# The down projection of a feed-forward block as one level of Strassen's seven products, with the weight sums on GpSimd

## The chip, the cores and the metric

The kernel runs on one core of a Trainium2 chip. The metric is the device time of one execution in microseconds (us); lower is better. TensorE (PE in the rows) does the matrix products, VectorE (DVE), ScalarE (ACT) and GpSimd (POOL) the elementwise work, and SyncE (SP) issues the loads and stores. All five run their own instruction streams in order and wait for one another through semaphores.

## The reference

One decoder layer over 512 tokens of width 1024. Three parallel mixers (a convolution module, sparse attention, a state-space scan) are followed by a feed-forward block, which is all that matters here:

```
h = rms_norm(x, norm_ffn_g[i])
f = causal_dwconv(h @ w_up[i], ffn_conv_w[i], ffn_conv_b[i])
fa, fg = jnp.split(f, 2, axis=-1)
x = x + (jax.nn.silu(fg) * fa) @ w_down[i]
```

Inputs and output are float32. `w_up` is 1024 x 5632 and `w_down` is 2816 x 1024, so the down projection multiplies a 512 x 2816 matrix g by a 2816 x 1024 matrix.

## The kernel before

**Products in three terms.** To keep float32 accuracy each operand of a large product is split in two: a high part, rounded to the matmul's input form (ACT copies it, `ACT.Copy`), and a low part, what is left (DVE subtracts). `product` then issues three matmuls for each pair of 128x128 stationary tile and 128x512 moving tile: high by high, high by low and low by high.

**Staging of the weights.** SP loads a chunk of 1 MB as 128 x 2048 numbers into one of two slots of `w_raw`; ACT writes `w_hi`, DVE writes `w_lo` (`part_lo`), PE multiplies. SP loads chunk c when `w_lo` of chunk c - 2 is made; ACT splits chunk c when PE is through with chunk c - 2 (`split_hi` waits on `acc_step`).

**The up projection** is a loop over 22 chunks (`NF`), two in each turn. A chunk gives two PSUM banks, the gate and the value of 128 channels. ACT moves a bank to `f` with the first tap of the 3-tap convolution, DVE adds the other two taps (`scalar_tensor_tensor`, reading the bank), ACT takes the SiLU, DVE multiplies gate and value to `gg`, ACT makes `g_hi` and DVE `g_lo`. So the activations g are ready as 22 tiles of 128 channels by 512 tokens.

**The down projection** is a loop over 11 chunks of two channel tiles each. For every chunk PE goes over 4 token tiles by 2 column halves, which are the 8 PSUM banks, and issues 2 x 3 matmuls into each: 48 matmuls of 512 columns for a chunk, 528 in all. All 8 banks accumulate until the last chunk. Then DVE adds each bank to the residual `x2` into `y_out` and SP stores it. The two loops that feed it are one line each:

```
for c in range(DN0 + 1, len(CHUNKS)):
    split_hi(c)
...
for c in range(DN0 + 1, len(CHUNKS)):
    part_lo(dve, c, w_lo_ready)
```

GpSimd has no instruction in either projection. Earlier it works on the convolution (`u_acc`, line 776), on the state-space scan (`xd`, `xskip`, `xdd`, lines 803 to 808) and on the second norm (`x2n`, line 821), while DVE makes `w_lo` (line 607), normalises `k_tok` (line 1259) and adds banks to the residual (line 1430). The prediction uses those stretches for its prices.

Of the kernel before, what the change touches and what calls it, by code (L numbers as in the profile page):

```python
# [15 lines left out]
P = 128  # L16
# [324 lines left out]
for j in range(NF // 2):  # L341
    STEP[("chunk", DN0 + j)] = STEP0 + 2 * NF + j + 1
# [18 lines left out]
DOWN_BANK = [7, 4, 5, 6] + FFN_BANK  # L361
# [5 lines left out]
def build(nc, x, rel_bias, norm_mix_g, w_in, conv_dw_w, conv_dw_b, conv_ln_g, conv_ln_b, q_norm_g,  # L367
# [6 lines left out]
    with ExitStack() as ctx:  # L374
# [30 lines left out]
        wlo = at("w_lo", [P, NSLOT, 2048], F32R)  # L405
        hhi = at("h_hi", [P, KD, SEQ], F32R)
# [66 lines left out]
        ghi = at("g_hi", [P, NF, SEQ], F32R, mix0)  # L473
        glo = at("g_lo", [P, NF, SEQ], F32R, mix0 + NF * SEQ * 4)
        ffn = mix0 + 2 * NF * SEQ * 4
        fbuf = at("f", [P, 4, SEQ], F32, ffn)
        sg = at("sg", [P, 2, SEQ], F32, ffn + 8 * K)
        gg = at("gg", [P, 2, SEQ], F32, ffn + 12 * K)
        y_out = at("y_out", [P, 8, 512], F32, ffn)
        assert max(top[0], ffn + 16 * K) <= nc.sbuf_usable_end  # L480
# [30 lines left out]
        def sem(name):  # L511
            return ctx.enter_context(nc.semaphore(name))
# [45 lines left out]
        y_ready = sem("y_ready")  # L558
# [41 lines left out]

        def part_lo(eng, c, ready):
# [10 lines left out]
        def _(sp):  # L612
            def load(c):
# [20 lines left out]
                elif what == "down":  # L634
                    dst = slot.rearrange("p (k n) -> p k n", k=2)
                    for k in range(2):
                        r = P * (2 * i + k)
                        sp.dma_start(dst[:, k], w_down[r:r + P, :]).then_inc(done, 16)
# [72 lines left out]
            with sp.Fori(0, NF // 2 - 1) as n:  # L711

                for s in range(2):
# [3 lines left out]
                    for v, c0 in enumerate((D_FF, 0)):  # L717
                        src = w_up[:, bass.ds(n * (2 * P) + (c0 + P * (2 + s)), P)]
                        sp.dma_start(dst[:, :, v], src.rearrange("(k p) n -> p k n", p=P))\
                            .then_inc(w_landed[c % NSLOT], 16)  # L720
            for c in range(DN0, len(CHUNKS)):
                load(c)
            for t in range(NT):
                for half in range(2):
                    sp.wait_ge(y_ready, 2 * t + half + 1)
                    sp.dma_start(out[P * t:P * t + P, 512 * half:512 * half + 512],
                                 y_out[:, 2 * t + half, :]).then_inc(s_yout, 16)
# [4 lines left out]
        def _(pool):  # L732
# [25 lines left out]
            for s in PLAN:  # L758
# [64 lines left out]
                elif k == "lnn":  # L823
                    pool.wait_ge(lnv_ready, s[1] + 1)
                    inverse_root(lnr[:, s[1]:s[1] + 1], mv[:, s[1], 1:2], lnr_ready)

        @block.scalar
        def _(act):
# [249 lines left out]
            with act.Fori(0, NF // 2) as n:  # L1078
                for s in range(2):

                    c = UP0 + s + 1
                    act.wait_ge(w_landed[c % NSLOT], n * 32 + 32 * (c // NSLOT + 1))
                    if s == 0:
                        act.wait_ge(acc_step, n * 4 + STEP0)
                    else:
                        act.wait_ge(acc_step, n * 4 + STEP0 + 2)
                    act.activation(whi[:, c % NSLOT, :], wraw[:, c % NSLOT, :], ACT.Copy)\  # L1087
                        .then_inc(w_hi_ready, 1)


                    act.wait_ge(gg_ready, n * 2 + (s + 1))
                    for v in range(2):
                        act.wait_ge(acc_step, n * 4 + STEP0 + 2 * s + v + 1)
                        tile = n * 2 + (s + (NF if v == 0 else 0))
# [4 lines left out]
                            .then_inc(f_ready, 1)  # L1099

                    act.wait_ge(drained[FFN_BANK[2 * s]], n + (ROUND0[2 * s] + 1))
                    act.activation(sg[:, s, :], fbuf[:, 2 * s, :], ACT.Silu).then_inc(sg_ready, 1)
                    act.wait_ge(gg_ready, n * 2 + (s + 2))
                    act.activation(ghi[:, bass.ds(n * 2 + s, 1), :],
                                   gg[:, s:s + 1, :], ACT.Copy).then_inc(ghi_ready, 1)
            for c in range(DN0 + 1, len(CHUNKS)):
                split_hi(c)
# [3 lines left out]
        def _(dve):  # L1111
# [323 lines left out]
            with dve.Fori(0, NF // 2) as n:  # L1435
                for s in range(2):

# [4 lines left out]
                        .then_inc(w_lo_ready, 1)  # L1442

                    for v in range(2):
                        dve.wait_ge(f_ready, n * 4 + (2 * s + v + 1))
                        tile = n * 2 + (s + (NF if v == 0 else 0))
                        for i in range(1, FK):
# [8 lines left out]
                            else:  # L1456
                                ins.then_inc(drained[FFN_BANK[2 * s + v]], 1)
                    dve.wait_ge(sg_ready, n * 2 + (s + 1))

                    dve.wait_ge(drained[FFN_BANK[2 * s + 1]], n + (ROUND0[2 * s + 1] + 1))  # L1460
                    dve.wait_ge(glo_ready, n * 2 + (s + 1))
                    dve.tensor_tensor(gg[:, s, :], fbuf[:, 2 * s + 1, :], sg[:, s, :], ALU.mult)\
                        .then_inc(gg_ready, 1)
                    dve.wait_ge(ghi_ready, n * 2 + (s + 1))
                    jj = n * 2 + s
                    dve.tensor_tensor(glo[:, bass.ds(jj, 1), :], gg[:, s:s + 1, :],
                                      ghi[:, bass.ds(jj, 1), :].bitcast(F32), ALU.subtract)\
                        .then_inc(glo_ready, 1)
            for c in range(DN0 + 1, len(CHUNKS)):
                part_lo(dve, c, w_lo_ready)  # L1470
            for t in range(NT):
                for half in range(2):
                    i = 2 * t + half
                    dve.wait_ge(acc_step, STEP[("chunk", len(CHUNKS) - 2)] + i + 1)
                    dve.tensor_tensor(y_out[:, i, :], bank[DOWN_BANK[i]][:, :],
                                      x2[:, t, 512 * half:512 * half + 512], ALU.add)\
                        .then_inc(y_ready, 1)
# [3 lines left out]
        def _(pe):  # L1481
# [321 lines left out]
            for j in range(NF // 2):  # L1803
                c = DN0 + j
                pe.wait_ge(w_lo_ready, c + 1)

                pe.wait_ge(glo_ready, 2 * j + 3)
                w_h, w_l = (w[:, c % NSLOT, :].rearrange("p (k n) -> p k n", k=2)
                            for w in (whi, wlo))
                for t in range(NT):  # L1810
                    q = slice(P * t, P * t + P)
                    for half in range(2):
                        f = slice(512 * half, 512 * half + 512)
                        b = DOWN_BANK[2 * t + half]
                        if j == 0:

                            pe.wait_ge(drained[b], DRAINS[b] + (NF // 2 if b < 4 else 0))
                        ins = product(bank[b][:, :],
                                      [(ghi[:, 2 * j + kk, q], glo[:, 2 * j + kk, q],
                                        w_h[:, kk, f], w_l[:, kk, f]) for kk in range(2)],  # L1820
                                      first=j == 0, last=j == NF // 2 - 1)
                        if j == NF // 2 - 1 or (t, half) == (NT - 1, 1):
                            ins.then_inc(acc_step, 1)
# [20 lines left out]
```

## Time and profile before

| | |
|---|---|
| time, median of 3 runs (lowest to highest) | 743.92 us (742.28 to 743.94) |
| the profiled execution: time / span from first to last instruction | 740.51 us / 738.4 us |
| busy share of the span: PE, DVE, ACT, POOL | 97%, 62%, 47%, 20% |
| granted TensorE clock over the span | 1.00 |
| moved by DMA | 69.48 MB |

The span of the profiled execution is 2.1 us shorter than its time, and that time is 3.4 us below the median of the three runs. A busy share is an average over stages; an engine that is not the bottleneck may idle at no cost.

### The profile page before, as it was taken

Reading aid. Unit: us, or ns where it says so; the run is one execution under the profiler, and the core shown is the slowest. Engines: PE = TensorE matmul, PEld = TensorE weight load, DVE = VectorE, ACT = ScalarE, POOL = GpSimd, SP = SyncE. Lnnn points to the kernel's source line nnn. Section 1 sums busy time; section 2 is a strip of 40 time slices with the busy share of each in tenths; the row PEclk is TensorE's granted clock in tenths of the full one; section 3 lists DMA queues with packets and bytes.
Section 4 is the critical chain, followed back from the end, with each engine's and each line's share of the span. In section 5 each row is a group of like instructions: output and inputs, shape, how many; then the busy total and the mean of one; then the engine's idle time right before and its main releaser. Section 6 shows DMA issues by size and latency. Waiting matters only on the chain.

```text
span 738.4 us, 9646 instructions
## 1 busy us (share of the span) xinstructions
PE 715.6 (97%) x3490; PEld 577.0 (78%) x3494; DVE 458.5 (62%) x696; ACT 350.6 (47%) x532; POOL 145.5 (20%) x114
## 2 busy tenths in 40 slices
PE   4999999999999997999999999999999999999998
PEld 3777887667667786888898888888888888888886
DVE  5379989987998736666666556566565655221222
ACT  6353664989778484533464344434434433122120
POOL 2000569925555103333400000000000000000000
PEclk9999999999999999999999999999999999999999
DMA  8731314221111331212403432442442332313302
GB/s 251 232 105 58 114 61 112 81 91 58 57 58 58 105 125 57 87 57 59 110 27 93 114 96 74 114 112 61 111 114 73 97 114 105 123 59 112 114 1 114
DMA packets 78048, 69.48 MB, mean 94 GB/s; under 512 B 5815, under 2 KB 64535, under 8 KB 78015
## 3 DMA queue, kind: packets, MB, share of 16 engines
q1 hardware_dynamic: 77871, 68.51, 30.1%
q8 instruction: 21, 0.34, 0.2%
q10 hardware_dynamic: 144, 0.52, 0.2%
q14 instruction: 12, 0.10, 0.0%
HBM read 66.91 MB, written 2.12 MB: 93 GB/s over the span
## 4 chain that ended last, share of the span: by engine, by line
PE 85%; ACT 6%; DVE 5%; issue 2%; DMA 1%; SPq 0%; POOL 0%; DVEq 0%; ACTq 0%
PE bank L1487 74%; PE bank L1493 3%; PE bank L1507 2%; DMA w_raw<-in_w_in 1%; ACT w_hi L850 1%; PE bank L1695 1%; DVE u_acc L597 1%; PE bank L1747 1%; PE bank L1671 1%; PE bank L1721 1%; DVE w_lo L607 1%; ACT tapped L1045 1%; DVE xbcT L1295 1%; PE bank L1646 1%; ACT prob L968 1%
## 5 line engine op out<-in xcount | busy, mean ns | idle before, releaser
L1487 PE MATMUL bank<-h_hi,w_hi 128*128 128x512 f32 (+1 forms) x496 | 192.9, 389 | 0.0
L1487 PE MATMUL bank<-h_lo,w_hi 128*128 128x512 f32 (+1 forms) x496 | 189.9, 383 | 0.0
L1487 PE MATMUL bank<-h_hi,w_lo 128*128 128x512 f32 (+1 forms) x496 | 189.8, 383 | 0.0
L607 DVE TENSOR_TENSOR w_lo<-w_raw,w_hi 128x2048 fp32r<-128x2048 f32 x34 | 79.1, 2328 | 85.5 <-ACT w_hi L850 85.4
L1487 PEld LDWEIGHTS bank<-h_hi,w_hi 128*128 128x128 f32 x496 | 93.2, 188 | 25.4 <-issue 7.8
L1487 PEld LDWEIGHTS bank<-h_hi,w_lo 128*128 128x128 f32 x496 | 93.2, 188 | 18.6
L1487 PEld LDWEIGHTS bank<-h_lo,w_hi 128*128 128x128 f32 x496 | 93.3, 188 | 17.3
L850 ACT ACTIVATE w_hi<-w_raw 128x2048 fp32r<-128x2048 f32 x34 | 65.0, 1911 | 80.5 <-PE bank L1487 77.8
L776 POOL TENSOR_TENSOR u_acc<-tapped,u_acc 128x511 f32<-128x511 f32 (+29 forms) x60 | 90.1, 1502 | 46.1 <-ACT tapped L1045 43.0
L1448 DVE SCALAR_TENSOR_TENSOR f<-bank,prm,f 128x511 f32<-128x511 f32 x88 | 65.8, 747 | 51.3 <-ACT f L1095 44.9
L1095 ACT ACTIVATE f<-bank,prm 128x512 f32<-128x512 f32 x44 | 33.8, 769 | 95.3 <-PE bank L1487 95.3
L1487 PE MATMUL bank<-w_hi,g_hi 128*128 128x512 f32 x176 | 68.5, 389 | 0.0
L1487 PE MATMUL bank<-w_lo,g_hi 128*128 128x512 f32 x176 | 68.5, 389 | 0.0
L1487 PE MATMUL bank<-w_hi,g_lo 128*128 128x512 f32 x176 | 68.5, 389 | 0.0
L1440 DVE TENSOR_TENSOR w_lo<-w_raw,w_hi 128x2048 fp32r<-128x2048 f32 x22 | 50.4, 2292 | 23.1 <-ACT w_hi L1087 23.1
L597 DVE SCALAR_TENSOR_TENSOR u_acc<-u_in,prm,u_acc 128x511 f32<-128x511 f32 (+29 forms) x60 | 51.9, 877 | 0.8
L1487 PE MATMUL bank<-w_hi,h_hi 128*128 128x512 f32 x128 | 51.2, 400 | 0.0
L1045 ACT ACTIVATE tapped<-u_in,prm 128x511 f32<-128x511 f32 (+29 forms) x60 | 40.2, 703 | 21.4 <-POOL u_acc L776 15.5
L1487 PE MATMUL bank<-w_hi,h_lo 128*128 128x512 f32 x128 | 50.0, 390 | 0.0
L1487 PE MATMUL bank<-w_lo,h_hi 128*128 128x512 f32 x128 | 49.9, 390 | 0.0
L756 POOL TENSOR_TENSOR stats<-stats 128x1 f32<-128x1 f32 (+1 forms) x24 | 23.1, 967 | 108.0 <-DVE stats L1362 47.0
L1087 ACT ACTIVATE w_hi<-w_raw 128x2048 fp32r<-128x2048 f32 x22 | 41.8, 1902 | 0.0
(225 smaller groups left out, 1016.7 us busy)
## 6 DMA issues: line engine op xcount, KB each, us to landing
w_raw<-in_w_up SPq DMA_DIRECT2D x44, 512.0 KB, 4.6
w_raw<-in_w_in SPq DMA_DIRECT2D x34, 512.0 KB, 4.6
w_raw<-in_w_down SPq DMA_DIRECT2D x22, 512.0 KB, 4.2
w_raw<-in_w_out SPq DMA_DIRECT2D x12, 512.0 KB, 4.5
x_in<-in_x SPq DMA_DIRECT2D x4, 512.0 KB, 6.8
tbias<-distance_table SPq DMA_DIRECT2D x1, 2048.0 KB, 8.1
x<-in_x SPq DMA_DIRECT2D x4, 512.0 KB, 7.5
out_x<-y_out SPq DMA_DIRECT2D x8, 256.0 KB, 2.0
```

The source lines that it names most:

```text
L597: eng.scalar_tensor_tensor(out=u_acc[:, j, i:], in0=u_in[:, j, 0:SEQ - i], scalar=w, in1=u_acc[:, j, i:], op0=ALU.mult, op1=ALU.add).then_ ...
L607: eng.tensor_tensor(wlo[:, slot, cols], wraw[:, slot, cols], whi[:, slot, cols].bitcast(F32), ALU.subtract).then_inc(ready, 1)
L756: pool.tensor_tensor(out_, in_, half_neg[:, 0:n], ALU.pow).then_inc(ready, 1)
L776: pool.tensor_tensor(u_acc[:, j, i:], tapped[j][:, i % 4, 0:SEQ - i], u_acc[:, j, i:], ALU.add).then_inc(dw_taps[j], 1)
L850: act.activation(whi[:, c % NSLOT, :], wraw[:, c % NSLOT, :], ACT.Copy)\
L1045: act.activation(tapped[j][:, i % 4, 0:SEQ - i], u_in[:, j, 0:SEQ - i], ACT.Copy, scale=prm[:, c:c + 1]).then_inc(dwp_ready, 1)
L1087: act.activation(whi[:, c % NSLOT, :], wraw[:, c % NSLOT, :], ACT.Copy)\
L1095: act.activation(fbuf[:, 2 * s + v, :], bank[FFN_BANK[2 * s + v]][:, :], ACT.Identity, bias=prm[:, bass.ds(tile + R_FB, 1)], scale=prm[:, ...
L1440: dve.tensor_tensor(wlo[:, c % NSLOT, :], wraw[:, c % NSLOT, :], whi[:, c % NSLOT, :].bitcast(F32), ALU.subtract)\
L1448: ins = dve.scalar_tensor_tensor(out=fbuf[:, 2 * s + v, i:], in0=bank[FFN_BANK[2 * s + v]][:, 0:SEQ - i], scalar=prm[:, bass.ds(tile + (R_ ...
L1487: ins = pe.matmul(o, a, b, start=first and i == 0 and q == 0, stop=last and i == n - 1 and q == 2)
L1493: return pe.transpose(o, in_, ident[0:n, 0:n])
```

## The change

The channel tiles are taken in 11 pairs, tile j with tile j + 11, and Strassen's scheme is used on the 2 x 2 blocks that a pair makes: token halves of 256 on the side of g (A11, A21 from tile j, A12, A22 from tile j + 11) and column halves of 512 on the side of the weights (B11, B12, B21, B22). Seven products of sums take the place of eight plain ones. Seven sums of 256 x 512 would need 14 PSUM banks, and there are 8, so the 11 pairs are gone through twice: a first pass for four of the sums (m6, m2, m4, m1: 8 banks) and a second for three (m5, m3, m7: 6 banks). The step p runs from 0 to 21 (`ND`), and p = 11 to 21 is the second pass.

* PE issues 4 x 2 x 3 = 24 matmuls in each step of the first pass and 18 in each of the second; the last two steps are issued together.
* The weights are loaded twice (1 MB for a step of the first pass, 0.75 MB in the second) into a ring of four raw buffers. POOL makes the sums of weight blocks in place (`weight_sums`): 1024 + 512 columns for a step of the first pass, 512 + 512 in the second. Then ACT and DVE split them into a ring of three high and low buffers.
* DVE makes the sums of activation blocks (`parts_sum`), ACT and DVE split these (`parts_hi`, `parts_lo`) into a ring of five. The first four steps are prepared inside the up loop.
* The seven sums are combined into `x2` while the second pass runs and at its end: 18 adds on DVE (`add_to`), four copies of banks on ACT (`kept`), four adds on POOL.
* The up loop takes its chunks in the order of the pairs (0, 11, 1, 12, ...), keeps g unsplit in `g_raw`, and no longer makes `g_hi` and `g_lo`.

```diff
-CHUNKS += [("up", j) for j in range(NF)]
+NP2 = NF // 2
+CHUNKS += [("up", j // 2 + NP2 * (j % 2)) for j in range(NF)]
 DN0 = len(CHUNKS)
-CHUNKS += [("down", j) for j in range(NF // 2)]
+ND = 2 * NP2
+NRAW, NHI, NPART, AHEAD = 4, 3, 5, 4
...
+FIRST = (("m6", 1, 0), ("m2", 0, 2), ("m4", 2, 3), ("m1", 3, 1))
+SECOND = (("m5", 2, 0), ("m3", 0, 2), ("m7", 1, 1))
...
+            def load_down(p):
+
+                if p == 0:
+                    sp.wait_ge(w_lo_ready, DN0 - 1)
+                elif p == 2:
+                    sp.wait_ge(w_lo_ready, DN0)
+                elif p == 3:
+                    sp.wait_ge(acc_step, STEP0 + 2 * NF)
+                elif p >= NRAW:
+                    sp.wait_ge(w_lo_ready, DN0 + p - NRAW + 1)
...
+            def weight_sums(p):
+                pool.wait_ge(d_landed[p % NRAW], 32 * (p // NRAW + 1))
+                w = draw[p % NRAW]
+                if p < NP2:
+                    w = w.rearrange("p (k n) -> p k n", k=4)
+                    pool.tensor_tensor(w[:, 1::2, :], w[:, 1::2, :],
+                                       w[:, 0:1, :].to_broadcast([P, 2, 512]), ALU.add)\
+                        .then_inc(w_sum_ready, 1)
+                    pool.tensor_tensor(w[:, 2, :], w[:, 0, :], w[:, 2, :], ALU.subtract)\
+                        .then_inc(w_sum_ready, 1)
+                else:
+                    w = w[:, 0:1536].rearrange("p (k n) -> p k n", k=3)
+                    pool.tensor_tensor(w[:, 0, :], w[:, 0, :], w[:, 2, :], ALU.subtract)\
+                        .then_inc(w_sum_ready, 1)
+                    pool.tensor_tensor(w[:, 1, :], w[:, 1, :], w[:, 2, :], ALU.add)\
+                        .then_inc(w_sum_ready, 1)
...
-            for c in range(DN0 + 1, len(CHUNKS)):
-                split_hi(c)
+            def down_hi(p):
+
+                act.wait_ge(w_sum_ready, 2 * p + 2)
+                if p in (1, 2):
+                    act.wait_ge(acc_step, STEP0 + 2 * NF)
+                else:
+                    act.wait_ge(pair_done, p - NHI + 1)
+                act.activation(dhi[p % NHI][:, 0:width(p)], draw[p % NRAW][:, 0:width(p)], ACT.Copy)\
+                    .then_inc(w_hi_ready, 1)
...
-            for c in range(DN0 + 1, len(CHUNKS)):
-                part_lo(dve, c, w_lo_ready)
...
+            for p in range(2, ND):
+                if p == NP2 + 1:
+                    for t in range(2):
+                        dve.wait_ge(m_done, t + 1)
+                        add_to(2 + t, 1, bank[PAIR_BANK[0][t]][:, :], ALU.add)
+                down_lo(p)
+                if p + 2 < ND:
+                    parts_lo(p + 2)
+                if p + 3 < ND:
+                    parts_sum(p + 3)
...
+            for p in range(NP2):
+                pair_ready(p)
+                for m, (_, w_col, g_col) in enumerate(FIRST):
+                    for t in range(2):
+                        if p == 0:
+                            b = PAIR_BANK[m][t]
+                            pe.wait_ge(drained[b], DRAINS[b] + (NP2 if b < 4 else 0))
+                        ins = part_product(p, m, w_col, g_col, t, p == 0, p == NP2 - 1)
```

POOL's stream ended with the second norm before the up projection; these are its last rows before the change.

```order
L821 TENSOR_TENSOR x2n<-x_113,gf_row 128x512 x4
L756 TENSOR_TENSOR stats<-stats 128x1 x4
L374 UNCONDITIONAL_BRANCH
```

After those rows the changed kernel goes on with two additions for each of the 22 steps; these are the ones of the first three (`w_raw` and `down_raw` are the raw buffers of the ring).

```order
L876 TENSOR_TENSOR w_raw<-w_raw 128x2x512
L879 TENSOR_TENSOR w_raw<-w_raw 128x512
L876 TENSOR_TENSOR down_raw_124<-down_raw_124 128x2x512
L879 TENSOR_TENSOR down_raw_124<-down_raw_124 128x512
L876 TENSOR_TENSOR w_raw<-w_raw 128x2x512
L879 TENSOR_TENSOR w_raw<-w_raw 128x512
```

What is new is that POOL stands between the landing of the weights and ACT's copy in every step, with every operand in SBUF.

DVE's stream in the down projection before was ten subtractions in one row, then the eight final adds.

```order
L607 TENSOR_TENSOR w_lo<-w_raw,w_hi 128x2048 x10
L1475 TENSOR_TENSOR y_out<-bank,x_113 128x512 x8
L374 UNCONDITIONAL_BRANCH
```

In the changed kernel one step of the first pass (p = 5, buffers by their numbers) is five rows: the low part of the weights, the low parts of the activation sums of step 7 (768 and 256 columns), and the sums of step 8.

```order
L1611 TENSOR_TENSOR down_lo_127<-down_raw_124,down_hi_126 128x2048
L1640 TENSOR_TENSOR g_parts<-g_sum_120,g_parts 128x768
L1643 TENSOR_TENSOR g_parts<-g_raw,g_parts 128x256
L1624 TENSOR_TENSOR g_sum_119<-g_raw 128x256
L1626 TENSOR_TENSOR g_sum_119<-g_raw 128x512
```

One subtraction for 48 matmuls has become five operations for 24, all of them `TENSOR_TENSOR` with both inputs in SBUF. In the second pass the five are 1536, 512, 256, 256 and 256 columns wide, for 18 matmuls.

## Rows read from the trace of the kernel before

**Rows 1.** Chain that ended last from 590 us: start us, length us, what.
```profile
589.78 145.53 PE bank L1487 x642
...
735.33 0.69 DVE y_out L1475
```

**Rows 2.** Stages: from:to, length, busy us PE, PEld, DVE, ACT, POOL; clock, DMA, GB/s.
```profile
0.00:15.00 15.00, 5.19 (x29) 4.37 (x30) 6.10 (x10) 9.26 (x15) 5.27 (x16) 1.00 0.91 265
...
500.00:615.60 115.60, 115.60 (x512) 95.75 (x511) 70.24 (x74) 46.66 (x53) 0.00 (x0) 1.00 0.33 94
615.60:735.30 119.70, 119.69 (x529) 98.80 (x527) 30.63 (x21) 20.98 (x13) 0.00 (x0) 1.00 0.24 89
735.30:738.40 3.10, 0.00 (x0) 0.00 (x0) 0.69 (x1) 0.00 (x0) 0.00 (x0) 1.00 0.43 169
```

**Rows 3.** Timeline of PE at the first down-projection matmuls: start us, length us, instruction.
```profile
615.45 0.39 PE L1487 MATMUL bank<-w_hi,g_hi 128*128 128x512 f32 x1
615.68 0.39 PE L1487 MATMUL bank<-w_lo,g_hi 128*128 128x512 f32 x1
```

**Rows 4.** Groups by line, down projection: instruction xcount | busy us, mean ns | idle before, releaser.
```profile
L1487 PE MATMUL bank<-w_hi,g_hi 128*128 128x512 f32 x176 | 68.5, 389 | 0.0
...
L607 DVE TENSOR_TENSOR w_lo<-w_raw,w_hi 128x2048 fp32r<-128x2048 f32 x10 | 22.9, 2292 | 74.2 <-ACT w_hi L850 74.2
L850 ACT ACTIVATE w_hi<-w_raw 128x2048 fp32r<-128x2048 f32 x10 | 19.1, 1915 | 76.6 <-PE bank L1487 76.6
...
L1104 ACT ACTIVATE g_hi<-gg 128x512 f32 x1 | 0.6, 633 | 2.1 <-DVE gg L1462 2.1
```

**Rows 5.** Timeline of POOL and DVE at 117 us, in the convolution's stretch.
```profile
117.35 4.15 POOL L776 TENSOR_TENSOR u_acc<-tapped,u_acc 128x502 f32<-128x502 f32 x1
...
117.09 0.68 DVE L1259 TENSOR_TENSOR k_tok<-k_tok,stats 128x512 f32<-128x512 f32 x1
117.69 2.28 DVE L607 TENSOR_TENSOR w_lo<-w_raw,w_hi 128x2048 fp32r<-128x2048 f32 x1
119.89 0.68 DVE L1259 TENSOR_TENSOR k_tok<-k_tok,stats 128x512 f32<-128x512 f32 x1
```

**Rows 6.** Timeline of POOL and DVE at 281 us, in the state-space scan.
```profile
281.03 1.04 POOL L805 TENSOR_TENSOR xskip<-xs_tok,stats 128x512 f32<-128x512 f32 x1
282.04 3.09 POOL L808 TENSOR_TENSOR xdd<-xd,stats 128x512 f32<-128x512 f32 x1
...
280.94 0.68 DVE L1430 TENSOR_TENSOR x<-bank,x 128x512 f32<-128x512 f32 x1
281.53 2.69 DVE L607 TENSOR_TENSOR w_lo<-w_raw,w_hi 128x2048 fp32r<-128x2048 f32 x1
```

**Rows 7.** POOL groups by line with shapes apart, then POOL's timeline at 356 us.
```profile
L776 POOL TENSOR_TENSOR u_acc<-tapped,u_acc 128x494 f32<-128x494 f32 x2 | 6.0, 3014 | 0.2
...
L776 POOL TENSOR_TENSOR u_acc<-tapped,u_acc 128x490 f32<-128x490 f32 x2 | 2.1, 1050 | 0.5 <-ACT tapped L1045 0.4
...
356.83 1.29 POOL L821 TENSOR_TENSOR x2n<-x,gf_row 128x512 f32<-128x512 f32 x1 [1.21 <-DVE x L1430]
```

**Rows 8.** Timeline of ACT and DVE after the last up product; then the weights' DMA issues.
```profile
615.80 0.78 ACT L1095 ACTIVATE f<-bank,prm 128x512 f32<-128x512 f32 x1 [4.34 <-PE bank L1487]
...
616.72 1.64 DVE L1448 SCALAR_TENSOR_TENSOR f<-bank,prm,f 128x511 f32<-128x511 f32 x2 [2.05 <-ACT f L1095]
...
w_raw<-in_w_down SPq DMA_DIRECT2D x22, 512.0 KB, 4.2
```

**Rows 9.** Timeline of PE around its longest pause after the start.
```profile
291.63 0.39 PE L1487 MATMUL bank<-w_hi,att_lo 128*128 128x512 f32 x1
294.45 1.06 PE L1493 MATMUL bank<-ident,u_tok 128*128 128x128 f32 x8 [2.42 <-DVE state L1358]
...
295.58 0.39 PE L1487 MATMUL bank<-w_lo,att_hi 128*128 128x512 f32 x1
295.81 0.39 PE L1487 MATMUL bank<-w_hi,att_lo 128*128 128x512 f32 x1
```

More of the change, by code:

```diff
@@ new lines, in up_two @@
+                    if pair and s == 0:
+                        p = n + (-1)
+                        act.wait_ge(g_sum_ready, n * 2)
+                        hi = part[:, bass.ds(p, 1), 0, :]
+                        act.activation(hi[:, :, 0:768], gsum[0][:, :].unsqueeze(1), ACT.Copy)\
+                            .then_inc(ghi_ready, 1)
+                        act.activation(hi[:, :, 768:1024], g_raw[:, bass.ds(n + (NP2 - 1), 1), 256:512],
+                                       ACT.Copy).then_inc(ghi_ready, 1)
@@ new lines, in _ @@
+            up_two(0)
+            with act.Fori(1, AHEAD + 1) as n:
+                up_two(n, pair=True)
+            with act.Fori(AHEAD + 1, NP2 - 1) as n:
+                up_two(n)
+            up_two(NP2 - 1, last=True)
+            for p in range(2, ND):
+                down_hi(p)
+                if AHEAD <= p + 2 < ND:
+                    parts_hi(p + 2)
+                if p == NP2 + 1:
+                    for n, b in enumerate(PAIR_BANK[1] + PAIR_BANK[2]):
+                        act.wait_ge(m_done, 2 + n + 1)
+                        act.activation(kept[:, n, :], bank[b][:, :], ACT.Copy).then_inc(m_kept, 1)
@@ L1434, in _, with up_two @@
             dve.sem_inc(glo_ready, 1)
-            with dve.Fori(0, NF // 2) as n:
+            def up_two(n, pair=False, last=False):
                 for s in range(2):
@@ new lines, in _, with add_to @@
+            added, n_added = {}, [0]
+            def add_to(t, half, term, op):
+                if (t, half) in added:
+                    dve.wait_ge(x_added, added[(t, half)])
+                n_added[0] += 1
+                added[(t, half)] = n_added[0]
+                c = x2[:, t, 512 * half:512 * half + 512]
+                dve.tensor_tensor(c, c, term, op).then_inc(x_added, 1)
+            up_two(0)
+            with dve.Fori(1, AHEAD + 1) as n:
+                up_two(n, pair=True)
@@ new lines, in _ @@
+            for t in range(2):
+                dve.wait_ge(m_done, 8 + t + 1)
+                add_to(t, 0, bank[PAIR_BANK[0][t]][:, :], ALU.subtract)
+            for t in range(2):
+                add_to(t, 1, bank[PAIR_BANK[0][t]][:, :], ALU.add)
+            for t in range(2):
+                dve.wait_ge(m_done, 10 + t + 1)
+                add_to(t, 1, bank[PAIR_BANK[1][t]][:, :], ALU.add)
+            for t in range(2):
+                add_to(2 + t, 1, bank[PAIR_BANK[1][t]][:, :], ALU.add)
@@ L1480, in _ @@
+            for t in range(2):
+                dve.wait_ge(m_done, 12 + t + 1)
+                add_to(t, 0, bank[PAIR_BANK[2][t]][:, :], ALU.add)
         @block.tensor
@@ new lines, in part_product, with pair_ready @@
+            def part_product(p, m, w_col, g_col, t, first, last):
+                g_hi, g_lo = parts_of(p)
+                q = slice(256 * g_col + P * t, 256 * g_col + P * t + P)
+                f = slice(512 * w_col, 512 * w_col + 512)
+                return product(bank[PAIR_BANK[m][t]][:, :],
+                               [(g_hi[:, q], g_lo[:, q], dhi[p % NHI][:, f], dlo[p % NHI][:, f])],
+                               first=first, last=last)
+            def pair_ready(p):
+                pe.wait_ge(w_lo_ready, DN0 + p + 1)
+                pe.wait_ge(glo_ready, 2 * p + 3)
```

259 lines of the change are left out of this document (191 added, 68 removed).

## The prediction

> **What bounds the kernel now.** First the chain of waits, the view that follows the end back to what held it up: from 590 us on it is one unbroken run of matmuls, then the last add [rows 1]. Then the stages: in the last up chunks and in the whole down projection PE is busy all the time, at a granted clock of 1.00, DVE for 61% of the one and 26% of the other, POOL not at all [rows 2]. So here time is PE's work, and a matmul taken away is time gained as long as PE stays fed. The price of a matmul is the distance of two starts, not the length shown: 0.23 us [rows 3], exactly 119.7 us / 528 = 0.2267 us, where the row's mean of 389 ns counts the overlap twice [rows 2 to 4].
>
> **What the change removes.** 11 steps of 24 matmuls and 11 of 18 are 462 instead of 528: 66 fewer, 66 x 0.2267 = **15.0 us** off PE, which then needs 104.7 us: 5.44 us for a step of the first pass, 4.08 us in the second. The page "TensorE: Matmul & The Clock Gate" of the Trainium skill (section "Wait — 56ns, not 53.3ns?") puts back-to-back matmuls of 512 columns 215.7 ns apart at full clock; by that the gain would be 14.2 us. The rows here say 226.7 ns, and I go by them.
>
> **What it adds, engine by engine.** On DVE, instructions queued behind one another start 0.60 us apart at 512 columns (117.09 to 117.69) and 2.20 us at 2048 (117.69 to 119.89) [rows 5], so 1.04 ns a column; from that line I estimate 1.67 us at 1536, 0.87 at 768 and 0.33 at 256. A step of the first pass is 2.20 + 0.87 + 0.33 + 0.33 + 0.60 = 4.33 us, of the second 1.67 + 0.60 + 3 x 0.33 = 3.26 us. ACT copies 2048 columns in 1.92 us and 512 in 0.63 [rows 4]; by the line between them a step is 1.92 + 0.85 + 0.42 = 3.2 us, then 2.5 us. The loads are 1.05 MB in 5.44 us, 193 GB/s, and DMA has moved 265 GB/s here [rows 2]. POOL has not made these sums before. The nearest rows are its additions and products of 512 columns or a little less: 1.04 us (`xskip`), 1.05 us (490 columns of `u_acc`), 1.29 us (`x2n`, two whole operands) [rows 6, 7]. I call the price of 512 columns u, bound it by 1.04 and 1.29 and take 1.15, since the weight sums read two long operands as `u_acc` and `x2n` do. A step is 3u = 3.45 us, then 2u = 2.3 us. Every engine by itself fits below PE's 5.44 and 4.08 us.
>
> **What is not hidden: POOL and DVE take turns.** Read rows 6 as a pair. POOL's `xdd` starts at 282.04 and takes 3.09 us for work that `xskip`, of the same size, did in 1.04. DVE's `w_lo` runs from 281.53 to 284.22, and `xdd` ends 0.91 us after it: it stood still until DVE was through. The other way round, `w_lo` took 2.69 us instead of the usual 2.29 [rows 4, 6], because `xskip` still ran until 282.07 when it began. Rows 5 show it over three DVE instructions in a row: POOL's addition starts at 117.35, DVE goes through `k_tok`, `w_lo`, `k_tok` until 120.57, POOL ends at 121.50. And in rows 7 the same addition costs 1.05 us in one place and 3.01 us in another. What excludes POOL is a DVE `TENSOR_TENSOR` with both inputs in SBUF; `x<-bank,x`, with one input in PSUM, ran across `xskip` from 280.94 to 281.62 and neither was longer than usual [rows 6].
>
> All five DVE instructions of a step are of the excluding form, and so are all of POOL's. So their times add: in the first pass 4.33 + 3.45 = **7.8 us** a step against PE's 5.44, in the second 3.26 + 2.3 = 5.6 against 4.08. PE stops being the bound, and the pair DVE and POOL takes its place. ACT's copy of the weights (1.92 us) lies beside POOL's first sum of the next step (2u = 2.3 us) and costs nothing; without that cover it would add 1.9 us a step.
>
> **The sum**, from the last up product at 615.5 us, called 0:
> 1. *Until POOL first gets in: 12.4 us.* ACT splits the weights of step 1 (1.92) ahead of its last move of a bank to `f` (0.78) [rows 4, 8], for which DVE waits: 2.7. DVE: two taps 1.64 [rows 8], `w_lo` of step 1 2.20 (6.5), the gating product 0.60, sums of step 4 0.93, `w_lo` of step 2 2.20, low parts of step 4 1.20, sums of step 5 0.93: 12.4 us. The raw weights of step 3 are asked for at 0 and land at about 4.2 [rows 8], but POOL finds DVE busy without a break. The sums of steps 0 to 2 lie in the up projection's last chunks, where DVE has 39% of its time free [rows 2].
> 2. *DVE's work from there to the low weights of step 21:* weights 8 x 2.20 + 11 x 1.67 = 36.0; low parts of the activation sums 6 x 1.20 + 11 x 0.93 = 17.4; activation sums 5 x 0.93 + 11 x 0.66 = 11.9; the four adds of `kept`, both inputs in SBUF, 2.4. Together 67.7 us. The six adds from PSUM in between don't exclude POOL; they lie beside its sums (if not, 3.6 us more).
> 3. *POOL's work for steps 3 to 21:* 8 x 3 + 11 x 2 + 4 adds into `x2` = 50 units: 57.5 us (52.0 to 64.5).
> 4. *PE's last two steps,* issued together, can only start when the low weights of step 21 are there: 36 x 0.2267 = 8.2 us.
>
> That is 12.4 + 67.7 + 57.5 + 8.2 = 145.8 us from the last up product to the last matmul, against 119.7 now [rows 2]: **26.1 us longer** (20.6 at u = 1.04, 33.1 at u = 1.29). The tail stays: after the last matmul there were 3.1 us, an add and a store [rows 1, 2]; now the adds of m5 and m3 (8 x 0.60) lie beside the matmuls of m3 and m7 (2 x 2.7 us), and one add and one store follow the last product. In the up loop `g_lo` and `g_hi` of each chunk go and the sums of four steps come; DVE (61% busy) and ACT (40%) have room [rows 2]: nothing. Without that room the first four steps' 4 x 2.1 us would be added.
>
> The profiled execution took 740.5 us (span 738.4 and 2.1 around it), so it would become 766.6; the median of the runs lies 3.4 us higher, and I give the forecast there: 743.9 + 26.1 = **770 us**. The likeliest case's own range is 760 to 781: u from 1.04 to 1.29 makes 764.5 to 777.0, and some 4 us more either way are for handing over (a waiting POOL instruction ended 0.91 us after DVE, not 1.04: a little is gained each time) and for the adds from PSUM.
>
> **Rivals.**
> * *The two don't exclude each other here, and the gain comes.* Then PE is bound by 104.7 us, plus 1.1 for step 1, whose low weights come at 6.5 us while PE is through with step 0 at 5.44. That is 13.9 us less: **730 us**. For it: each engine alone fits. Against it: rows 5 to 7 show the exclusion wherever such an instruction of DVE met POOL. It decides from the point at which, of POOL's 3.45 us a step, 7.8 - 5.44 = 2.4 us run beside DVE; with part of that, the time lies between 730 and 770. Chance 9% for a gain, 2% for a time within 0.3% of now, which is about what a measurement of this kernel tells from no change.
> * *The pauses take PE's clock down.* In the forecast PE waits 2.4 us in every step. At the lower of its two levels, 1.2 instead of 2.4 GHz, a step of the first pass takes 2 x 5.44 = 10.9 us, more than 7.8, and PE is the bound again: 8 x 3.1 + 9 x 2.6 + 8.2 = 56 us on top, **826 us** if it lasted through the stage. Against it: after its pause of 2.4 us at 292 us PE went on with matmuls 0.23 us apart [rows 9]. Chance 5%. The same page of the Trainium skill (section "HAM oscillation — how this bites in real kernels") tells of a kernel whose clock fell in the wait between any two tiles; by that rule this rival would be the case, and the pause in rows 9 is the trace's answer for a single one, not for 19 in a row.
> * *POOL's sums are dearer than any row,* since 2 x 512 columns with a repeated operand have no exact row: at u = 1.5 the sum is 75 us instead of 57.5, **787 us**. Chance 5%.
>
> **How the numbers follow.** Forecast 79%, gain 9%, no change 2%, clock 5%, dearer sums 5%. The range 756 to 785 holds nearly all of the likeliest case and part of the last rival and leaves out the gain and the clock, under 2 in 10. Faster by over 0.3%: 9%. Within: 2%. Slower: 89%.
>
> **What the profile of the changed kernel would show.** If right: in the down projection PE is busy for some 72%, its waits before the first matmul of a step put down to DVE's `w_lo`; POOL's sums of 512 columns have means of 3 us and more, because their waiting is counted in; DVE's `w_lo` waits for ACT, which waits for POOL; the busy times of DVE and POOL, overlaps taken off, fill the stage; matmuls stay 0.23 us apart. The prediction is wrong if POOL's sums take near 1 us beside a busy DVE (first rival), if matmul starts lie 0.4 us apart (second), or if PE waits for a landing instead: the load of step p is asked for when the low weights of step p - 4 are made, some 4 x 7.8 us ahead in the first pass, so I hold that for hidden.

## The result and the profile after

The changed kernel takes **769.62 us** (median of 4 runs, 768.44 to 771.12), the kernel before 743.17 on the same chip (742.28 to 743.94): a ratio of 1.0357, 95% interval 1.0332 to 1.0383. It is 26.4 us slower; 26.1 us were forecast. The profiled execution took 768.44 us, with a span of 766.7.

First the engines' busy times over the whole span, from the page of the profile after:

```profile
PE 716.9 (94%) x3428; PEld 572.8 (75%) x3428; DVE 566.7 (74%) x785; ACT 380.1 (50%) x569; POOL 256.5 (33%) x162
```

A share over the span hides the stage in question. The stages of after, in the columns of [rows 2]:

```profile
500.00:615.60 115.60, 115.60 (x512) 95.79 (x511) 68.56 (x65) 41.33 (x42) 15.98 (x6) 1.00 0.34 100
615.60:680.00 64.40, 51.76 (x200) 40.65 (x199) 59.75 (x39) 24.88 (x25) 44.13 (x17) 0.89 0.41 143
680.00:755.00 75.00, 59.96 (x236) 46.02 (x235) 74.82 (x70) 30.05 (x39) 50.95 (x26) 0.93 0.35 112
```

In the up projection's last chunks nothing has changed for PE, although POOL makes its first sums there. From 680 to 755 us DVE, the fourth number, is busy for 74.82 of 75 us, where before it was busy for 26% of the stage [rows 2]; PE has idle time. DVE's own timeline has no pause at all from 620.22 to 754.83 us, so in that stretch it waits neither for ACT nor for a landing. DVE's time includes standing still while POOL has its turn, as the timeline of DVE and POOL over one and a half steps shows (start us, length us, instruction):

```profile
659.25 2.03 DVE L1640 TENSOR_TENSOR g_parts<-g_sum,g_parts 128x768 fp32r<-128x768 f32 x1
661.20 0.41 DVE L1643 TENSOR_TENSOR g_parts<-g_raw,g_parts 128x256 fp32r<-128x256 f32 x1
661.53 0.41 DVE L1624 TENSOR_TENSOR g_sum<-g_raw 128x256 f32<-128x256 f32 x1
...
662.47 2.28 DVE L1611 TENSOR_TENSOR w_lo<-w_raw,w_hi 128x2048 fp32r<-128x2048 f32 x1
664.67 3.15 DVE L1640 TENSOR_TENSOR g_parts<-g_sum,g_parts 128x768 fp32r<-128x768 f32 x1
667.75 1.50 DVE L1643 TENSOR_TENSOR g_parts<-g_raw,g_parts 128x256 fp32r<-128x256 f32 x1
669.18 0.41 DVE L1624 TENSOR_TENSOR g_sum<-g_raw 128x256 f32<-128x256 f32 x1
...
670.11 4.50 DVE L1611 TENSOR_TENSOR w_lo<-down_raw,w_hi 128x2048 fp32r<-128x2048 f32 x1
674.53 2.04 DVE L1640 TENSOR_TENSOR g_part<-g_sum,g_part 128x768 fp32r<-128x768 f32 x1
676.49 0.41 DVE L1643 TENSOR_TENSOR g_part<-g_raw,g_part 128x256 fp32r<-128x256 f32 x1
...
664.25 2.76 POOL L876 TENSOR_TENSOR down_raw<-down_raw 128x1024 f32<-128x1024 f32 x1 [3.79 <-DMA down_raw<-in_w_down]
666.96 2.01 POOL L879 TENSOR_TENSOR down_raw<-down_raw 128x512 f32<-128x512 f32 x1
669.74 2.72 POOL L876 TENSOR_TENSOR w_raw<-w_raw 128x1024 f32<-128x1024 f32 x1 [0.77 <-DMA w_raw<-in_w_down]
672.41 3.34 POOL L879 TENSOR_TENSOR w_raw<-w_raw 128x512 f32<-128x512 f32 x1
```

The same subtraction of 256 columns takes 0.41 us at 661.20 and 1.50 at 667.75; the one of 2048 takes 2.28 at 662.47 and 4.50 at 670.11. POOL's sum of 1024 columns, asked for at 664.25, gets its turn when `w_lo` is through at 664.75 and ends at 667.01; DVE's next instruction, queued since 664.67, ends only at 667.82. In these steps they go one after the other, instruction by instruction. Two steps, from `g_parts` at 661.20 to `g_part` at 676.49, take 15.29 us, 7.65 each.

The chain that ended last (start us, length us, what) was an unbroken run of matmuls before [rows 1]. After, in its last stretch:

```profile
739.61 1.69 DVE g_part L1640
741.30 1.43 DVE g_part L1643
743.40 1.67 DVE w_lo L1611
...
748.88 1.68 DVE w_lo L1611
...
750.60 4.37 PE bank L1711 x18
...
755.08 8.46 PE bank L1711 x36
763.56 0.69 DVE x L1655
```

It goes over DVE until step 19's low weights are there (748.88 to 750.56); the 18 matmuls of step 19, the 36 of the last two steps and an add follow. Step 21's low weights come at 754.83, 0.25 us ahead of the first of the 36, so DVE and PE are all but level there.

The executions differ ahead of the down projection: its first matmul starts at 615.45 us before, at 617.33 after, and up to 618.90 in the runs below, while the up projection, from its first matmul (374.50 and 376.38) on, takes 240.95 us in both kernels. So the cleanest measure is the time from that first matmul to the end of the span: 122.95 us before (738.4 less 615.45), 149.37 after (766.7 less 617.33), **26.4 us longer**.

### The profile page after: what moved, and what is told of

Same layout as the page of the kernel before. It is cut to its first block, busy times and chain, and to the rows that moved or that the text cites. A ratio compares the mean times of both kernels' runs of the same rounds, so it can differ in the third digit from the quotient of the medians.

```text
span 766.7 us, 9684 instructions
## 1 busy us (share of the span) xinstructions
PE 716.9 (94%) x3428; PEld 572.8 (75%) x3428; DVE 566.7 (74%) x785; ACT 380.1 (50%) x569; POOL 256.5 (33%) x162
## 4 chain that ended last, share of the span: by engine, by line
PE 69%; DVE 21%; ACT 7%; issue 3%; DMA 1%; POOL 0%; DVEq 0%; ACTq 0%
PE bank L1711 57%; DVE w_lo L1611 4%; PE bank L1717 4%; DVE g_parts L1640 3%; DVE g_parts L1643 2%; DVE down_lo L1611 2%; PE bank L1731 1%; ACT tapped L1120 1%; PE bank L1919 1%; DVE g_part L1640 1%; ACT w_hi L925 1%; PE bank L1971 1%; DVE u_acc L611 1%; PE bank L1895 1%; PE bank L1945 1%
## 5 line engine op out<-in xcount | busy, mean ns | idle before, releaser
L876 POOL TENSOR_TENSOR w_raw<-w_raw 128x1024 f32<-128x1024 f32 x6 | 16.2, 2699 | 223.2 <-DMA w_raw<-in_w_down 223.2
L629 DVE TENSOR_TENSOR w_lo<-w_raw,w_hi 128x2048 fp32r<-128x2048 f32 x24 | 56.2, 2342 | 11.1 <-ACT w_hi L925 11.1
L1711 PE MATMUL bank<-w_hi,g_parts 128*128 128x512 f32 x168 | 55.3, 395 | 7.7 <-DVE w_lo L1611 7.7
L1558 DVE TENSOR_TENSOR w_lo<-w_raw,w_hi 128x2048 fp32r<-128x2048 f32 x22 | 54.7, 2486 | 3.4 <-ACT w_hi L1162 3.4
L925 ACT ACTIVATE w_hi<-w_raw 128x2048 fp32r<-128x2048 f32 x24 | 45.8, 1909 | 3.6 <-DMA w_raw<-in_w_in 2.2
L1711 PE MATMUL bank<-down_hi,g_parts 128*128 128x512 f32 x84 | 33.2, 459 | 13.9 <-DVE down_lo L1611 9.7
L1711 PEld LDWEIGHTS bank<-w_hi,g_parts 128*128 128x128 f32 x168 | 31.6, 188 | 17.1 <-DVE w_lo L1611 10.6
```

The costliest lines, as they stand in the source:

```text
L629: eng.tensor_tensor(wlo[:, slot, cols], wraw[:, slot, cols], whi[:, slot, cols].bitcast(F32), ALU.subtract).then_inc(ready, 1)
L1558: dve.tensor_tensor(wlo[:, c % NSLOT, :], wraw[:, c % NSLOT, :], whi[:, c % NSLOT, :].bitcast(F32), ALU.subtract)\
L1711: ins = pe.matmul(o, a, b, start=first and i == 0 and q == 0, stop=last and i == n - 1 and q == 2)
```

## The experiments

The theory (A): POOL's additions and DVE's instructions with two SBUF inputs exclude each other, so their times add. Rivals: POOL is a new link in the chain from a landing to PE, and its latency is what costs (B); the loads, their order, or PE's clock after its waits cost (C).

| kernel | median us | ratio to before, 95% interval | first down matmul to end, us |
|---|---|---|---|
| before | 742.3 to 743.2 | 1 | 122.95 |
| changed | 769.62 | 1.0357 (1.0332 to 1.0383) | 149.37 |
| e1 no sums | 730.75 | 0.9842 (0.9777 to 0.9908) | 111.1 |
| e2 fills | 734.69 | 0.9896 (0.9840 to 0.9952) | 115.1 |
| e3 sums nobody waits for | 763.53 | 1.0284 (1.0220 to 1.0349) | 145.4 |
| e4 half the columns | 744.85 | 1.0033 (1.0014 to 1.0052) | 125.8 |
| e5 sums on DVE | 746.73 | 1.0060 (1.0041 to 1.0078) | 127.8 |
| e6 two matmuls of three | 767.31 | 1.0339 (1.0314 to 1.0364) | 147.5 |
| e7 before, with additions | 742.46 | 0.9996 (0.9981 to 1.0010) | 123.0 |

The last column comes from one profiled execution each, worked out as above.

**e1: no sums on POOL.** POOL waits for the landing and signals; the rest is as changed.

```diff
-                    pool.tensor_tensor(w[:, 1::2, :], w[:, 1::2, :], ..., ALU.add)
+                pool.sem_inc(w_sum_ready, 1)
...
-                    pool.tensor_tensor(w[:, 2, :], w[:, 0, :], w[:, 2, :], ALU.subtract)
+                pool.sem_inc(w_sum_ready, 1)
```

> The 44 additions of weight blocks on POOL are left out; POOL still waits for each landing and signals, so the weights are used unsummed and the output is not the reference's. Theory A (POOL's and DVE's instructions with two SBUF inputs exclude each other, so their times add): POOL's 62 us leave the stage, DVE's 4.33 us a step fit under PE's 5.44, PE is the bound: 743 - 14 = 729 us (726 to 734), PE over 95% busy in the down projection, DVE's 256-column operations back at 0.4 us. Theory B (the sums are a link in the chain from landing to matmul and the ring of buffers is too short for it): also faster, about 730. Theory C (the loads of twice the bytes, or PE's lower clock after its pauses, hold the stage): still over 743, with waits for landings or with slow matmuls.

Measured: 730.75 us. From the stages and the groups by line of e1:

```profile
615.60:720.00 104.40, 102.26 (x449) 83.68 (x448) 86.78 (x107) 55.54 (x63) 7.82 (x4) 1.00 0.51 169
L1631 DVE TENSOR_TENSOR g_parts<-g_raw,g_parts 128x256 fp32r<-128x256 f32 x14 | 6.9, 494 | 0.0
```

PE is the bound again and the clock stays at 1.00, with the same loads and the same DVE work. What the sums cost is the difference to the changed kernel, 38.9 us. C falls as far as the loads go: without the sums they hold nothing up. Sums free of charge would so have given some 730 us.

**e2: fills instead of sums.** From step 3 on, at the same place in the chain, POOL fills a buffer of its own, four times 1024 columns in a step of the first pass and three times in the second, and reads nothing.

```diff
-                    pool.tensor_tensor(w[:, 1::2, :], w[:, 1::2, :], ..., ALU.add)
+                for i in range(4 if p < NP2 else 3):
+                    link(pool.memset(sg[:, :, :], 0.5))
```

> In place of each step's two additions POOL fills a 1024-column buffer of its own four times (three times in the second pass), each fill after the one before is done, and signals only then; the weights are used unsummed. POOL is busy about as long as its sums would be alone (3.5 to 4 us a step) and stands at the same place of the chain, but it reads nothing from SBUF. Theory A, if it is POOL's reading that excludes DVE's second input: near the kernel without sums, 728 to 737 us. Theory A, if any POOL access to SBUF excludes it: near 770. Theory B: 760 to 772, since the link is as long as before.

Measured: 734.69 us. The groups by line of e2:

```profile
L880 POOL MEMSET sg<- 128x1024 f32 x65 | 62.2, 957 | 259.2 <-DMA w_raw<-in_w_down 251.3 <-POOL sg L880 2.8 <-DMA down_raw<-in_w_down 2.4
L1639 DVE TENSOR_TENSOR g_parts<-g_raw,g_parts 128x256 fp32r<-128x256 f32 x14 | 5.9, 418 | 0.0
```

In a step of the first pass POOL works for 3.8 us between landing and ACT, a little more than the sums take by themselves, and the kernel is still faster than before. DVE's subtraction of 256 columns is at its undisturbed 0.42 us. B falls as the cause of the loss: a link of that length costs 4.0 us against e1, not 38.9. And in the changed kernel DVE has no pause in which it would wait for the link.

**e3: additions that nobody waits for.** From step 3 on POOL adds as many columns in a buffer of its own; ACT waits for the landing alone.

```diff
-                    pool.tensor_tensor(w[:, 1::2, :], w[:, 1::2, :], ..., ALU.add)
+                    link(pool.tensor_tensor(v, v, ones[:, :].unsqueeze(1).to_broadcast([P, n, P]), ALU.add))
...
-                act.wait_ge(w_sum_ready, 2 * p + 2)
+                act.wait_ge(d_landed[p % NRAW], 32 * (p // NRAW + 1))
```

> POOL makes additions of the same sizes (1024 and 512 columns, then 512 and 512) from step 3 on, when a step's weights land, but on a buffer of its own that nobody reads; ACT splits the landed weights without waiting for POOL, so the weights are used unsummed. Theory A: the two engines still take turns; the sum loses only POOL's place in the chain: 755 to 770 us, with DVE's 256-column operations at 1 us and more. Theory B: nobody waits for POOL, 728 to 735 us.

Measured: 763.53 us. The groups by line of e3, of DVE (up to 735 us) and of POOL, and one row of POOL's timeline:

```profile
L1637 DVE TENSOR_TENSOR g_parts<-g_raw,g_parts 128x256 fp32r<-128x256 f32 x12 | 13.7, 1143 | 0.0
...
L879 POOL TENSOR_TENSOR sg<-sg,ones 128x1024 f32<-128x1024 f32 x8 | 22.3, 2787 | 256.4 <-DMA w_raw<-in_w_down 248.1 <-DMA down_raw<-in_w_down 8.1
...
735.55 12.32 POOL L879 TENSOR_TENSOR sg<-sg,ones 128x512 f32<-128x512 f32 x1 [8.58 <-DMA down_raw<-in_w_down]
```

The stage is 4.0 us shorter than in the changed kernel (145.4 after 149.4), but all the rest of the loss is there with nobody waiting: DVE's 256 columns take 1.14 us on the mean instead of 0.42. The 4.0 us are not shown to be the price of the link. The addition of the last row was ready at 735.55 and ended at 747.87, when DVE had gone through 14 more queued instructions at their undisturbed lengths and paused at 746.71; so the last six additions, this one and those behind it, cost DVE little here. e2 and e3 together separate reading from waiting, and the loss goes with reading. The page "SBUF — State Buffer" of the Trainium skill (section "Who interferes with whom") says that a DVE instruction with two SBUF inputs contends with a GpSimd instruction that reads SBUF, and not with one that only writes it; these two runs agree, with 1.14 us in the one and 0.42 in the other for the same 256 columns.

**e4: half the columns.** POOL sums 256 of each 512 columns.

```diff
+                h = slice(0, 256)
-                    pool.tensor_tensor(w[:, 2, :], w[:, 0, :], w[:, 2, :], ALU.subtract)
+                    pool.tensor_tensor(w[:, 2, h], w[:, 0, h], w[:, 2, h], ALU.subtract)
```

> POOL sums only the first 256 of each 512 columns of a weight block, at the same places and with the same waits; the other columns are used unsummed. Theory A: POOL's work for steps 3 to 21 falls from 46 units of 1.25 us to about half, 29 us less plus some fixed cost that stays: 769.6 - 27 = 742 us (738 to 748). A step of the first pass is then 4.33 + 1.95 = 6.3 us, still over PE's 5.44, so PE still waits in the first pass. Theory B: also less, by the latency alone, 1.9 us a step in the first pass and 1.25 in the second if all of it were on the path: 741 us; the two differ here only in DVE's operations, which by A are stretched by the half additions and by B are not.

Measured: 744.85 us. The stages of e4:

```profile
615.60:720.00 104.40, 93.80 (x387) 73.76 (x386) 99.63 (x98) 49.26 (x57) 61.55 (x37) 0.97 0.50 166
```

The loss is not in proportion: the first half of the columns costs 14.1 us, the second 24.8. With no sums PE is the bound and DVE has 17 us free in this stretch (86.78 of 104.40 in e1), which the first half uses up; from there on POOL's time is paid in full. That reading is argued from the two runs, not tested by itself.

**e5: the sums on DVE.** From step 3 on DVE makes the weight sums and the four adds of `kept`; POOL keeps the first three steps. The whole computation is done.

```diff
                 down_lo(p)
...
+                if p + 2 < ND:
+                    weight_sums(p + 2)
+                if p in (16, 17):
...
+                        dve.tensor_tensor(c, c, kept[:, n0 + t, :], ...)
```

> The whole computation, with the weight sums of steps 3 to 21 and POOL's four adds into the residual moved to DVE, whose price of 512 columns is 0.60 us where POOL's was 1.25; POOL keeps the sums of steps 0 to 2. Theory A: DVE is the bound alone, 4.33 + 1.73 = 6.06 us a step in the first pass and 3.26 + 1.20 = 4.46 in the second, 12.4 + 67.7 + 3.6 (adds from PSUM) + 29.4 (sums and four adds) + 8.2 = 121 us from the last up product to the last matmul, 148 in the changed kernel and 119.7 before: 742.5 + 1.6 = 744 us (739 to 750). Theory B (the link's latency counts): the sums are still a link, now 1.73 and 1.20 us long instead of 3.7 and 2.5, which would take 2.0 us off a first-pass step and 1.3 off one of the second: 769.6 - 8 x 2.0 - 11 x 1.3 = 739 us. Rival: DVE's queue, now 7 instructions a step, stands still for a landing or for ACT, over 752 us.

Measured: 746.73 us. The stages of e5, and one group:

```profile
680.00:720.00 40.00, 32.99 (x139) 25.35 (x138) 40.00 (x64) 20.00 (x26) 0.00 (x0) 1.00 0.32 104
L1640 DVE TENSOR_TENSOR down_raw<-down_raw 128x1024 f32<-128x1024 f32 x4 | 4.9, 1226 | 0.0
```

It is 23 us faster than the changed kernel, because DVE needs 1.23 us for 1024 columns where a sum on POOL puts DVE off by 2.2 us (768 columns take 3.08 us from start to start at 664.67 in the changed kernel, 0.87 undisturbed). Against before it is 0.6% slower: DVE alone is still the bound in the stretch shown, busy without a break from 680 to 720 us, while PE has 7 us free. Of the runs that do the whole work none is faster than the kernel before.

**e6: a third of PE's work taken out.** One of the three matmuls of each product of the down projection is left out of the changed kernel.

```diff
-                return product(bank[PAIR_BANK[m][t]][:, :], ...)
+                pe.matmul(o, g_hi[:, q], dhi[p % NHI][:, f], start=first, stop=False)
+                return pe.matmul(o, g_hi[:, q], dlo[p % NHI][:, f], start=False, stop=last)
```

> The changed kernel with one of the three matmuls of every product of its down projection left out (the one that multiplies the low part of the activation sums with the high part of the weights): 24 instead of 24 + 12 matmuls in the last two steps, 16 instead of 24 in a step of the first pass, 12 instead of 18 in the second; all work of POOL, DVE and ACT stays, and the result lacks those products. If DVE and POOL together are the bound, PE's third of the work is worth only what stands at the end, 12 matmuls x 0.227 = 2.7 us: 767 us against 769.6 (764 to 769). If the matmuls set the pace too, because they ran at the lower clock after the long waits (0.89 and 0.93 in the stage), the third fewer shows in every step: at 0.43 us apart a step of 24 is 10.3 us and one of 16 is 6.9, and of 24 at the mean pitch of 0.357 us seen after a long wait it is 8.6 against 5.7; with some 0.5 to 1 us gained in each of 19 steps the time would be 750 to 760 us.

Measured: 767.31 us. The stages of e6, PE's timeline after one of its waits, and two rows of POOL and DVE:

```profile
615.60:680.00 64.40, 42.70 (x133) 31.45 (x131) 60.89 (x38) 23.80 (x25) 45.44 (x18) 0.81 0.40 143
...
633.35 0.80 PE L2033 MATMUL bank<-down_hi,g_parts 128*128 128x512 f32 x1 [3.45 <-DVE down_lo L1611]
633.94 0.63 PE L2034 MATMUL bank<-down_lo,g_parts 128*128 128x512 f32 x1
634.37 0.63 PE L2033 MATMUL bank<-down_hi,g_parts 128*128 128x512 f32 x1
...
686.02 9.02 POOL L883 TENSOR_TENSOR w_raw<-w_raw 128x512 f32<-128x512 f32 x1 [7.66 <-DMA w_raw<-in_w_down]
...
697.84 2.53 DVE L1611 TENSOR_TENSOR w_lo<-w_raw,w_hi 128x1536 fp32r<-128x1536 f32 x1 [2.76 <-ACT w_hi L1195]
```

The clock is lower still, 0.81, and matmuls start 0.43 us apart after a wait; even so the time is 2.3 us shorter, not longer. The last two steps start 137.0 us after the first down matmul (753.44 less 616.43; the first start is read from PE's timeline) and 137.8 in the changed kernel (755.08 less 617.33). So neither the number of matmuls nor their clock sets the pace of the 19 steps, and C falls for the clock too. DVE waited 6.7 us for ACT's copies in this run, in two places of the second pass. The rows show the first: POOL's sum, ready at 686.02, did not get in until DVE had gone through its queue, ACT waited for the sum and DVE then for ACT. POOL was at work during both waits, so one of the two engines was always busy and the times still add.

**e7: the same additions in the kernel before.** From the last gating product on, POOL makes e3's additions back to back; nobody waits for them but the last adds.

```diff
+            pool.wait_ge(gg_ready, NF + 1)
+            for p in range(3, 22):
+                for n in ((8, 4) if p < 11 else (4, 4)):
+                    link(pool.tensor_tensor(v, v, ones[:, :].unsqueeze(1).to_broadcast([P, n, P]), ALU.add))
```

> The kernel before with POOL's additions put into its down projection: from the last gating product on POOL runs 8 x (1024 + 512) + 11 x (512 + 512) columns of additions in a buffer of its own, back to back, and nobody waits for them but the last adds, long after; the result is that of before. The two engines' times add here as well, but there is room for the sum: DVE has 30.6 us of work in 119.7 and POOL gets some 50 x 1.25 = 62 us, 93 together, and PE needs 10.9 us for each of DVE's weight splits, which can wait 2.7 us for POOL. So no change, 742.5 us (741 to 744), while DVE's w_lo should be longer than 2.29 us wherever it meets an addition, up to about 4.5 us. If POOL's additions cost something by themselves (a port of PE's operands, the clock), the time goes up by more than 2 us.

Measured: 742.46 us, no difference. The stages of e7 and its groups by line:

```profile
615.60:680.00 64.40, 64.40 (x286) 53.31 (x285) 23.64 (x12) 13.33 (x9) 56.74 (x28) 1.00 0.32 109
L607 DVE TENSOR_TENSOR w_lo<-w_raw,w_hi 128x2048 fp32r<-128x2048 f32 x10 | 28.8, 2882 | 67.0 <-ACT w_hi L856 67.0
```

DVE's `w_lo` grew from 2.29 us [rows 4] to 2.88, and PE never waited. The exclusion is there before as well; it costs something only where DVE and POOL together have more work than PE.

## Why the prediction was right, and where its steps were off

*PE's price and the work taken away* held: undisturbed matmuls are 0.227 us apart, and with the sums gone (e1) the stage is 11.9 us shorter. The first rival gave 13.9 for that; PE had small gaps even then (102.26 of 104.40 us).

*The two engines' times add*: held, and e2, e3 and e7 tell it from its rivals. A step took 7.65 us where 7.8 were forecast. In the second pass two steps without adds, from POOL's sum at 733.06 to the one at 744.01, took 10.95 us, 5.5 each where 5.6 were forecast.

*POOL's price* was too low. POOL's timeline has its sums without DVE in the way:

```profile
595.65 2.40 POOL L876 TENSOR_TENSOR w_raw<-w_raw 128x1024 f32<-128x1024 f32 x1 [217.40 <-DMA w_raw<-in_w_down]
598.01 1.30 POOL L879 TENSOR_TENSOR w_raw<-w_raw 128x512 f32<-128x512 f32 x1
599.26 2.85 POOL L876 TENSOR_TENSOR down_raw<-down_raw 128x1024 f32<-128x1024 f32 x1
...
702.38 1.28 POOL L883 TENSOR_TENSOR down_raw<-down_raw 128x512 f32<-128x512 f32 x1 [1.80 <-DMA down_raw<-in_w_down]
703.62 2.81 POOL L885 TENSOR_TENSOR down_raw<-down_raw 128x512 f32<-128x512 f32 x1
```

By the distance of starts a first-pass step is 2.36 + 1.25 = 3.61 us (3.45 forecast) and 512 columns of the second pass 1.24. The 50 units are then 8 x 3.61 + 11 x 2 x 1.24 + 4 x 1.24 = 61.1 us instead of 57.5, in the upper half of the range (52.0 to 64.5).

*Until POOL first gets in*: this event was wrong, the sum over it not. POOL was ready at 622.54 us, 5.2 after the last up product, when the load landed, and ran as soon as the one `w_lo` then under way was done (623.95), between two instructions that DVE had queued. The forecast let DVE finish all of its queue first, 12.4 us. What DVE had left over came later, and in a sum of both engines' work the order does not count. (At one place in e3 and two in e6 POOL did stand until DVE paused or came to an add from PSUM.) The load took some 5 us to land where 4.2 were put down.

*The sum*: from the last up product (617.3 us) to the last matmul (763.5) it is 146.2 us against 145.8, and part of that closeness is luck, as two terms missed in opposite directions. DVE works without a pause for 134.6 us, from 620.22 to 754.83. Its own work there is 77.4 us by the forecast's terms (12.4 less the 2.7 of waiting, and 67.7), and the six adds from PSUM are 3.6 us more: 81.0. By this sum POOL put DVE off by 53.6 us, where the forecast had 57.5 and POOL's own price gives 61.1. The rows show why it is less than the price: the 256 columns at 667.75 take 1.43 us from start to start, against 0.33 at 661.20, so a POOL sum of 512 columns puts DVE off by 1.1 us and not by 1.24. The adds from PSUM, on the other side, were put at nothing, beside POOL's sums, and were not hidden. DVE makes a pair of them from 707.91 to 709.11, while POOL waits for a landing until 709.80; the same goes for most of the pair at 701.46, and only the third had a POOL sum beside it (716.52 to 717.98).

```profile
709.80 2.20 POOL L883 TENSOR_TENSOR w_raw<-w_raw 128x512 f32<-128x512 f32 x1 [3.37 <-DMA w_raw<-in_w_down]
```

So 3.9 us less for POOL and 3.6 us more for these adds nearly cancel. The prediction had named both, with some 4 us either way.

*The last steps* took 8.46 us from the first of the 36 matmuls, 8.2 forecast. They were released by step 19's matmuls, 0.25 us after step 21's low weights, for which the forecast let them wait. The tail is the one add and store that was foreseen.

*The clock* was a rival with 5%, and part of it came. PE did not wait 2.4 us in every step, as forecast: its waits before a step go from none to 4.6 us, and after the longest ones matmuls ran at the lower clock. PE's timeline, around one of them:

```profile
629.39 0.39 PE L1711 MATMUL bank<-w_hi,g_parts 128*128 128x512 f32 x1
634.31 0.80 PE L1711 MATMUL bank<-down_hi,g_parts 128*128 128x512 f32 x1 [4.52 <-DVE down_lo L1611]
634.90 0.63 PE L1711 MATMUL bank<-down_lo,g_parts 128*128 128x512 f32 x1
635.33 1.05 PE L1711 MATMUL bank<-down_hi,g_parts 128*128 128x512 f32 x2
...
640.94 0.39 PE L1711 MATMUL bank<-down_lo,g_parts 128*128 128x512 f32 x1
641.17 0.62 PE L1711 MATMUL bank<-down_hi,g_parts 128*128 128x512 f32 x2
```

Starts are 0.43 us apart from 634.9 to some 640.5, where the granted clock is 0.50 (634.2 to 640.3), the lower of the two levels, 1.2 GHz; then they are 0.23 apart again. The rival's 826 us needed the low clock throughout; it came after some of the waits and went within the step, and DVE and POOL still took longer (e6). The prediction set the section "HAM oscillation — how this bites in real kernels" of the page "TensorE: Matmul & The Clock Gate" of the Trainium skill against its own pauses of 2.4 us. That went too far: the kernel told of there waited longer between its tiles. After waits of that length here, up to 2.7 us between two starts, this trace has at most 3 slow matmuls; in e6 there are up to 14.

*Signs in the profile that were named wrongly.* PE's share was forecast at 72% and is 80% (111.72 of 139.4 us); its slow matmuls count as busy. Matmuls did not stay 0.23 us apart. POOL's sums of 512 columns in the down projection have means of 1.73 to 2.93 us by group, not 3 and more. And `w_lo` does not wait for ACT behind POOL, as the waits of all engines after show (who waits for whom: us in total, times, longest):

```profile
ACT g_parts L1207 <- DVE g_sum L1633: 35.1, 9, 6.5
...
POOL down_raw L876 <- DMA down_raw<-in_w_down: 14.8, 3, 7.2
PE bank L1711 <- DVE down_lo L1611: 14.3, 4, 4.6
...
PE bank L1711 <- DVE w_lo L1611: 9.2, 8, 2.3
```

PE waits for DVE's low weights, as forecast, and once, for 4.2 us, for one of DVE's adds. But ACT waits for DVE, and POOL is ahead and waits for the next landing. POOL's waits cost nothing, since DVE works without a break meanwhile.

## What to carry to other kernels

Engines that each fit below the bound do not fit together if they exclude each other: add the times of POOL's reading instructions and of DVE's instructions with two SBUF inputs, and compare the sum with the bound, stage by stage. Here that sum came out a little high, as DVE was put off by 53.6 us where POOL's sums by themselves take 61.1. To save 15 us of matmuls with 61 us of POOL additions is a loss beside a DVE that has 17 us free (e1); the same columns added beside a DVE that is mostly idle cost nothing (e7). If such sums must be made, DVE makes them in little more than half the time by which POOL puts it off (e5).

## What the runs showed of the hardware that was not expected

* Who gets in when DVE and POOL both have work is not the same everywhere. In the changed kernel they take turns one instruction at a time: a DVE instruction of 0.41 us takes 1.50 when it meets a POOL sum of 512 columns, and POOL comes in between two DVE instructions that were queued before. But in e3 an addition of 512 columns stood for 12.32 us, in e6 a sum for 9.02, until DVE paused or came to an add from PSUM. What decides between the two stays open.
* POOL's fills of 1024 columns take 0.96 us beside a busy DVE and delay nothing (e2).
* PE's clock fell with waits in the middle of a stage. In the changed kernel 7 to 14 matmuls were 0.43 us apart after each of the four waits with 4.4 to 5.0 us between two starts, and at most 3 after those of up to 2.7 us. In e6, whose bursts of matmuls are shorter, 14 of 16 were after 1.9 us as well.
